# Decay exponents of the state-space scan by two row blocks of four heads, and the casts of the diagonals by group

**Trace summary.** The page is one execution under the profiler, slowest core; times in us unless marked ns, Lnnn a source line. Parts: engine busy times, 40 slices in busy tenths (PEclk is TensorE's granted clock), DMA queues, the critical chain, the costliest instruction groups (busy, mean ns, idle before and its releaser), DMA issues.

```text
span 3859.9 us, 81548 instructions; the slowest of 8 cores (3843.2 to 3859.9 us)
## 1 busy us (share of the span) xinstructions
PE 3591.3 (93%) x26672; PEld 1857.8 (48%) x26672; DVE 2241.0 (58%) x4449; ACT 1858.3 (48%) x4514; POOL 343.8 (9%) x711
## 2 busy tenths in 40 slices
PE   6768989999999999999999999999999999999997
PEld 3434545545545555555545544444444444445443
DVE  5646645756745656756656647465555657474641
ACT  4635636636635645745736724343343434343421
POOL 2211110100101001010000000000000000000000
PEclk9979999999999999999999999999999999999999
DMA  9966777665667567566576475646565656656464
GB/s 198 193 169 198 192 226 204 208 219 156 197 218 199 160 202 212 171 218 204 165 232 193 130 239 181 219 153 202 176 234 181 220 181 201 210 166 229 153 214 146
DMA packets 240153, 749.58 MB, mean 194 GB/s; under 512 B 31904, under 2 KB 51232, under 8 KB 239008
## 3 DMA queue, kind: packets, MB, share of 16 engines
q1 hardware_dynamic: 225920, 683.57, 53.9%
q0 software_dynamic: 13824, 60.79, 9.9%
HBM read 702.80 MB, written 126.35 MB: 215 GB/s over the span
## 4 chain that ended last, share of the span: by engine, by line
PE 71%; DVE 10%; issue 8%; ACT 6%; DMA 3%; POOL 1%; DVEq 0%; SPq 0%; ACTq 0%; POOLq 0%
PE ps L451 28%; PE ps L516 19%; PE ps L473 8%; PE ps L564 5%; PE ps L551 2%; ACT arena L993 2%; PE ps L437 1%; DVE sb_aT L1498 1%; DVE sb_mr L1383 1%; ACT sb_rl L1077 1%; DVE ps L1380 1%; DMA sb_aT<-convw 1%; PE ps L577 1%; PE ps L686 1%; PE ps L652 1%
## 5 line engine op out<-in xcount | busy, mean ns | idle before, releaser
L451 PE MATMUL ps<-sb_uTB,sb_wB 128*128 128x512 bf16 x4096 | 948.2, 383 | 12.7 <-DVE sb_hbuf L1147 11.5
L516 PE MATMUL ps<-sb_wB,sb_aT 128*128 128x512 bf16 x4096 | 943.0, 381 | 6.1 <-DVE sb_aT L1498 3.9
L451 PE MATMUL ps<-sb_uTA,sb_wA 128*128 128x512 bf16 x2688 | 623.1, 382 | 13.4 <-DVE sb_hbuf L1190 4.2
L451 PEld LDWEIGHTS ps<-sb_uTB,sb_wB 128*128 128x128 bf16 x4096 | 386.1, 99 | 461.7 <-issue 55.7
L516 PEld LDWEIGHTS ps<-sb_wB,sb_aT 128*128 128x128 bf16 x4096 | 387.4, 98 | 456.3 <-issue 37.3
L1498 DVE TENSOR_TENSOR sb_aT<-sb_rl,ps 128x512 bf16<-128x512 bf16 x512 | 341.7, 684 | 242.0 <-ACT sb_rl L1077 241.1
L451 PEld LDWEIGHTS ps<-sb_uTA,sb_wA 128*128 128x128 bf16 x2688 | 257.7, 98 | 311.4 <-issue 37.6
L993 ACT ACTIVATE arena<-ps,sb_negm 128x128 bf16<-128x128 f32 x512 | 180.9, 365 | 443.1 <-DVE sb_esk L1387 435.6
L1077 ACT ACTIVATE sb_rl<-ps 128x512 bf16<-128x512 f32 x512 | 298.8, 600 | 175.2 <-PE ps L451 123.9
L473 PE MATMUL ps<-sb_wA,arena 128*128 128x512 bf16 x1536 | 353.0, 383 | 9.6 <-DMA sb_wA<-wstream 6.1
L819 ACT ACTIVATE sb_junk<-ps 128x512 bf16<-128x512 f32 x256 | 149.5, 599 | 403.4 <-PE ps L473 320.3
(11 more groups left out here) (194 smaller groups left out, 4392.9 us busy)
## 6 DMA issues: line engine op xcount, KB each, us to landing
sb_wB<-wbf SPq DMA_DIRECT2D x480, 512.0 KB, 4.1
sb_wA<-wbf SPq DMA_DIRECT2D x400, 512.0 KB, 5.2
sb_hbuf<-x SPq DMA_DIRECT2D x64, 512.0 KB, 6.8
h<-sb_hbuf SPq DMA_DIRECT2D x64, 512.0 KB, 5.7
sb_hbuf<-h SPq DMA_DIRECT2D x128, 256.0 KB, 5.5
sb_hbuf<-h SPq DMA_DIRECT2D x64, 512.0 KB, 6.0
wbf<-wstream POOLq DMA_DIRECT2D x42, 512.0 KB, 7.9
sb_wA<-wstream POOLq DMA_DIRECT2D x32, 512.0 KB, 12.6
```

The lines of the kernel that those rows point to most:

```text
L451: m = e.matmul(bk, w3[:, f, j * 128:(j + 1) * 128], uT[:, f, :], start=(f == 0), stop=(f == 7))
L516: p = e.matmul(bk[c], aT[:, f, c * 128:(c + 1) * 128], w3[:, kk, :], start=(f == 0), stop=(f == 31))
```

**Timings so far.**

| what | value |
|---|---|
| time, median of 3 | 3870.47 us (3862.03 to 3871.8) |
| the profiled execution's own time | 3861.94 us |
| its span, slowest of 8 cores | 3859.9 us (3843.2 to 3859.9) |
| TensorE (PE) busy | 3591.3 us, 93% |
| TensorE busy in the first 240 us | 163.75 us |
| its weight loads (PEld) busy | 1857.8 us, 48% |
| VectorE (DVE) busy | 2241.0 us, 58% |
| ScalarE (ACT) busy | 1858.3 us, 48% |
| GpSimd (POOL) busy | 343.8 us, 9% |
| granted TensorE clock, slowest core | 0.980 |
| DMA | 749.58 MB, mean 194 GB/s |
| chain of waits, by engine | PE 71%, DVE 10%, issue 8%, ACT 6%, DMA 3% |

**Reference program.**

```python
# D_MODEL 1024, SEQ 4096, 32 heads of 64 in 8 groups of 4, state 128, chunks of 128
def rms_norm(x, w):
    return x * rsqrt(mean(x * x) + 1e-6) * w

def ssd_mixer(u, w_in, conv_w, conv_b, dt_bias, a_log, d_skip, norm_w, w_out):
    z, xbc, dt_raw = split(u @ w_in)
    xs, bmat, cmat = split(silu(causal_depthwise_conv(xbc, conv_w, conv_b)))   # width 4
    dt, a = softplus(dt_raw + dt_bias), -exp(a_log)
    for each chunk of 128 rows:
        cum = cumsum(dt * a)
        decay = exp(where(causal, cum[:, None] - cum[None, :], -inf))
        cb = cmat @ bmat.T                                    # per group
        y_intra = einsum(cb, decay, dt, xs)                   # per head
        y_inter = cmat @ state * exp(cum)
        state = state * exp(cum[-1]) + einsum(bmat, dt * exp(cum[-1] - cum), xs)
        y = y_intra + y_inter + d_skip * xs
    y = y * silu(z); y = y * rsqrt(mean over the group (y * y) + 1e-6) * norm_w
    return y @ w_out

def reference(x, ...):
    h = x
    for i in range(2):                    # layer 0: ssd_mixer, layer 1: sliding-window attention
        h = h + rms_norm(mixer_i(rms_norm(h, ...)), ...)
        h = h + rms_norm(square(relu(rms_norm(h, ...) @ w_up[i])) @ w_down[i], ...)
    return h
```

**Change tried.** The four products of the decay exponents become eight of 256 columns: a bank (2s + i) now holds the heads 2i and 2i + 1 over half s of the columns, so that the masked decays `MT` of the first two chunks are done after two of the four steps, and the products of chunks 0 and 1 wait for those two. The diagonals of groups 0 and 1 are loaded with a cast at the start; for each group of t = 0 GpSimd's queue casts the two diagonals of the group two further on into HBM, and SyncE's queue loads them from there, in t = 0 too. `RUNS` is another order of the same steps (only its first line is shown). Left out besides is the list of all counters.

```diff
--- before.py
+++ after.py
@@ -24,39 +24,39 @@
 
 
 RUNS = (
-    "PPPPPPPPXXPXXXXXXXPXXXXXXXXYXXYXYXXXYYXYYXXXXYXXXYYXXXXXXYXYYXYYXXYXXYXXYXXXYXXXXYXYXXYYXYXXYXYXXYYXYYXXYXXYXXXXXYYXYX"
...
+    "PPPPPPPPXXXPXXXXXXXXXXXXXXXXYXXYYXXXYYXYXXYXXYYXXXXXXYXXXYYXXYXYYXXYYXXXYXXXXYYXXXXXYYYYXXYYYYYXYXYXXYXYXXXXPXXXXXXYYY"
...
@@ -83,7 +83,6 @@
 NPR = 272
 C_ID = 0
 C_MASK = 128
-PAIRED = (0, 2, 1, 3)
 NCST = 256
 
 
@@ -338,7 +337,7 @@
 
         back_out = {"A": [count("back_outA%d" % i) for i in range(NA)],
                     "B": [count("back_outB%d" % i) for i in range(NB)]}
-        di_cast = count("di_cast")
+        g_cast = [count("g_cast%d" % i) for i in range(8)]
         cast_out = count("cast_out")
         cst_in, pcols_in, prep_in = count("cst_in"), count("pcols_in"), count("prep_in")
         wdt_in, matt_in, ind_in, bo_in = count("wdt_in"), count("matt_in"), count("ind_in"), count("bo_in")
@@ -356,6 +355,7 @@
         cs_in = [count("cs_in%d" % i) for i in range(2)]
         di_in = count("di_in")
         di_first = [count("di_first%d" % i) for i in range(2)]
+        di_early = [count("di_early%d" % i) for i in range(2)]
         pe = count("pe")
         init_v, init_a, init_p = count("init_v"), count("init_a"), count("init_p")
         ssa_set, sq_sum = count("ssa_set"), count("sq_sum")
@@ -364,8 +364,9 @@
         pn_mul, post_set = count("pn_mul"), count("post_set")
         relu_set, a_set = count("relu_set"), count("a_set")
         z_set, xr_act, xr_dve = count("z_set"), count("xr_act"), count("xr_dve")
-        cw_cast, cw_in = count("cw_cast"), count("cw_in")
+        cw_in = count("cw_in")
         cw_first = [count("cw_first%d" % i) for i in range(2)]
+        cw_early = [count("cw_early%d" % i) for i in range(2)]
         xc_set, xb_act = count("xc_set"), count("xb_act")
         xw_set = count("xw_set")
         g_set, e_set, mt_set = count("g_set"), count("e_set"), count("mt_set")
@@ -540,7 +541,7 @@
                         weights_done("A", wi)
                     yield
                 bk = [ps.take(E, "A", ("cv", t, g, i), (xc_set, (t, g, i))) for i in range(4)]
-                E.wait_ge(*((cw_in, (t, g)) if t else (cw_first[g % 2], g)))
+                E.wait_ge(*((cw_in, (t, g)) if t else ((cw_early if g >= 2 else cw_first)[g % 2], g)))
                 E.wait_ge(xr_dve, (t, g, "head"))
                 E.wait_ge(xr_act, (t, g, 2))
                 E.wait_ge(xr_dve, (t, g, 3))
@@ -589,10 +590,14 @@
                 E.wait_ge(cs_in[g % 2], (t, g))
                 for s in range(2):
                     bk = [ps.take(E, "A", ("R", t, g, 2 * s + i), (e_set, (t, g, 2 * s + i))) for i in range(2)]
-                    for i in range(2):
-                        rows = slice(64 * i, 64 * i + 64)
-                        m = e.matmul(bk[i], lhsG[rows, s * 128:(s + 1) * 128], rhsG[rows, s * T:(s + 1) * T], start=True, stop=True)
-                        pe.inc(m, ("R", t, g, 2 * s + i))
+                    for hh in range(2):
+                        ts = slice(hh * T + s * 256, hh * T + (s + 1) * 256)
+                        for i in range(2):
+                            rows = slice(64 * i, 64 * i + 64)
+                            m = e.matmul(bk[i][:, hh * 256:(hh + 1) * 256], lhsG[rows, hh * 128:(hh + 1) * 128], rhsG[rows, ts],
+                                         start=True, stop=True)
+                            if hh:
+                                pe.inc(m, ("R", t, g, 2 * s + i))
                     yield
                     yield
 
@@ -611,8 +616,8 @@
                 def intra(p):
                     bk = ps.take(E, "A", ("ya", t, g, p), (yi_set, (t, g, p, "sum")))
                     E.wait_ge(xb_act, (t, g, p))
-                    E.wait_ge(*((di_in, (t, g)) if t else (di_first[g % 2], g)))
-                    E.wait_ge(mt_set, (t, g, 3))
+                    E.wait_ge(*((di_in, (t, g)) if t else ((di_early if g >= 2 else di_first)[g % 2], g)))
+                    E.wait_ge(mt_set, (t, g, 2 * p + 1))
                     for cc in range(2):
                         c = 2 * p + cc
                         for j in range(4):
@@ -1250,7 +1255,10 @@
                     E.wait_ge(g_set, (t, g))
                     if last:
                         E.wait_ge(pe, ("ya",) + last + (1,))
-                    mt_set.inc(e.scalar_tensor_tensor(MT[:, PAIRED[j], :], Eb[j % 2], 1e30, Gm, ALU.min, ALU.mult), (t, g, j))
+                    hs, ts = slice(j % 2 * 2, j % 2 * 2 + 2), slice(j // 2 * 256, j // 2 * 256 + 256)
+                    mt_set.inc(e.scalar_tensor_tensor(MT[:, hs, ts], Eb[j % 2].rearrange("p (h t) -> p h t", h=2), 1e30,
+                                                      Gm[:, ts].unsqueeze(1).broadcast_to([128, 2, 256]), ALU.min, ALU.mult),
+                               (t, g, j))
                     yield
 
             def state(t, g, c):
@@ -1517,6 +1525,9 @@
                         for n, (rt, lt) in enumerate(((rhsG, lhsG), (rhsG2, lhsG2))):
                             ind_in.inc(e.dma_start(out=rt, in_=ind_d[:, 0:1024]), ("rhs", n), 16)
                             ind_in.inc(e.dma_start(out=lt, in_=ind_d[:, 1024:1280]), n, 16)
+                        cw_first[1].inc(e.dma_start(out=cwd2.rearrange("p a b -> p (a b)"), in_=cw_d[1]), 1, 16)
+                        for n, tile in enumerate((DI, DI2)):
+                            di_first[n].inc(e.dma_start(out=tile.rearrange("p j q -> p (j q)"), in_=di_d[n]), n, 16)
                     if 1 <= s < 5:
                         pre_chunk(("a", k), s - 1)
                     yield
@@ -1581,22 +1592,11 @@
                 u = U_CAST + 8 * (t - 2) + g
                 if U_CAST <= u < NU:
                     cast_out.inc(e.dma_start(out=wb_d[u], in_=ws_d[u]), u, 16)
-                if (t, g) == (0, 5):
-                    cw_cast.inc(e.dma_start(out=cwb_d.rearrange("g p f -> (g p) f"), in_=cw_d.rearrange("g p f -> (g p) f")), 0, 16)
-                if (t, g) == (0, 6):
-                    di_cast.inc(e.dma_start(out=db_d.rearrange("g p f -> (g p) f"), in_=di_d.rearrange("g p f -> (g p) f")), 0, 16)
-                for _ in range(5):
-                    yield
                 if t == 0:
-                    if last:
-                        E.wait_ge(pe, ("ya",) + last + (1,))
-                    di_first[g % 2].inc(e.dma_start(out=DI.rearrange("p j q -> p (j q)"), in_=di_d[g]), g, 16)
-                    if g < 7:
-                        if g:
-                            E.wait_ge(pe, ("cv", 0, g - 1, 3))
-                        cw_next = scan_set(0, g + 1)[6]
-                        cw_first[(g + 1) % 2].inc(e.dma_start(out=cw_next.rearrange("p a b -> p (a b)"), in_=cw_d[g + 1]), g + 1, 16)
-                for _ in range(8):
+                    q = (g + 2) % 8
+                    g_cast[q].inc(e.dma_start(out=cwb_d[q], in_=cw_d[q]), "cw", 16)
+                    g_cast[q].inc(e.dma_start(out=db_d[q], in_=di_d[q]), "di", 16)
+                for _ in range(13):
                     yield
 
             def ssd_b(t, g):
@@ -1827,15 +1827,18 @@
                                      (t, g, "r", i) if i == 0 else (t, g), 16)
                 for _ in range(9 - late):
                     yield
-                if t:
-                    E.wait_ge(pe, ("ya", t, g - 1, 1) if g else ("ya", t - 1, 7, 1))
-                    E.wait_ge(di_cast, 0)
-                    di_in.inc(e.dma_start(out=DI.rearrange("p j q -> p (j q)"), in_=db_d[g]), (t, g), 16)
-                if (t or g == 7) and (t, g) != (NT - 1, 7):
-                    E.wait_ge(pe, ("cv", t, g, 3))
-                    E.wait_ge(cw_cast, 0)
-                    cw_in.inc(e.dma_start(out=even_set[6].rearrange("p a b -> p (a b)"), in_=cwb_d[(g + 1) % 8]),
-                              (t, g + 1) if g < 7 else (t + 1, 0), 16)
+                if last:
+                    E.wait_ge(pe, ("ya",) + last + (1,))
+                    E.wait_ge(g_cast[g], "di")
+                    (di_in if t else di_early[g % 2]).inc(e.dma_start(out=DI.rearrange("p j q -> p (j q)"), in_=db_d[g]),
+                                                          (t, g) if t else g, 16)
+                nt, ng = (t, g + 1) if g < 7 else (t + 1, 0)
+                if nt < NT and (nt or ng >= 2):
+                    E.wait_ge(pe, ("cv",) + user_before(nt, ng) + (3,))
+                    E.wait_ge(g_cast[ng], "di")
+                    (cw_in if nt else cw_early[ng % 2]).inc(
+                        e.dma_start(out=scan_set(nt, ng)[6].rearrange("p a b -> p (a b)"), in_=cwb_d[ng]),
+                        (nt, ng) if nt else ng, 16)
                 for _ in range(8):
                     yield
 ```

(44 more changed lines are left out.)

**After the run.** The kernel needs nearly the same time, 0.26% more.

The changed kernel takes 3876.67 us (median of 11) beside 3870.47 us; the ratio is 1.0026, 95% interval [1.0015, 1.0037], so it is slower by some 10 us, which is small, but the interval leaves out 1.

What follows compares the result with a forecast made beforehand. TensorE, busy in 93% of the span, was taken to bound the kernel. Terms 14 + 6 + 4 - 6 = 18 us less gave 3870.5 to 3852 us, range 3828 to 3878.

Steps and rivals of the forecast that it cites:

- The order: Everywhere in the kernel: the lanes' changed order, priced by no row, widens the range and gets 4 us in favour.
- The wait for the convolution diagonals: First state-space row block: casts split by group remove TensorE's 13.1 us load wait and a smaller one, 14 us less.
- The strongest way to the other side: New order and small casts bring microsecond waits at a third of 64 groups; 13 us only move: 3885 us; slower 0.17.
- The earlier start of the products inside a chunk: State-space row blocks: needing two of four decay blocks relieves the bank wait at the convolutions, 6 us less for both.
- 256 more decay products and loads: State-space layer, 64 groups: eight half-width products instead of four; a tenth of a microsecond of loads per group costs 6 us.

Runs made afterwards that it cites:

- the casts alone: Kernel before with only the casts by group and early loads of the diagonals; old order, old decay products: ratio 0.9979 [0.9940, 1.0017].
- the decay part alone: Kernel before with only eight decay products of 256 columns and products inside a chunk waiting for two steps; old order, old casts: ratio 1.0000 [0.9988, 1.0013].

**Why the prediction was wrong.**

Forecast were 18 us less, 3852 us; by the ratio of the two kernels the change took 10 us more. The median of 3876.67 us lies just inside the stated range of 3828 to 3878 us, but on the other side of the time before. The main cause is the new order in which the four lanes of work follow one another.

- **The order, counted as 4 us in favour, cost some 13 to 17 us.** This is the step that failed: the prediction had no row for the order and gave it a gain. With both parts of the change kept and only the old order put back, the kernel took 0.9982 of the time before [0.9970, 0.9994]; with the new order 1.0026 [1.0015, 1.0037]. The difference, 0.0044 of 3870 us, is 17 us, by the two intervals some 6 us more or less; the traces of the two, compared for the same shares of TensorE's work, give 13 us. The kernel before with nothing but the new order of its attention layer took 1.0022 [1.0010, 1.0035] of its time, which is 8.5 us. The other 8 us stand in the last part of the scan (within row block t = 5 to the end of t = 7), 713.5 instead of 705.1 us for the same work. Only in row block 0 does the new order look like a gain, of 4 us (211.4 against 215.1 us with the old order), little more than what traces of one and the same code differ by there.
- **How the order costs.** Attention turns the probabilities on TensorE (L703 before, L708 after), VectorE copies them, and TensorE multiplies the copy with the values (L715, L720). The order says which work of the MLP (L451, L452) stands between. The same place of the layer on core 2, before (start, us, work, idle before):

```profile
2507.89 0.40 PE L703 MATMUL ps<-sb_ident_b,arena 128*128 128x128 bf16 x4
2508.12 3.62 PE L451 MATMUL ps<-sb_uTB,sb_wB 128*128 128x512 bf16 x16
2511.58 0.61 PE L727 MATMUL ps<-sb_ident_b,arena 128*128 128x128 bf16 x8
2513.38 0.39 PE L715 MATMUL ps<-arena 128*128 128x64 bf16 x8 [1.19 <-ACT arena L993]
2513.83 1.67 PE L451 MATMUL ps<-sb_uTB,sb_wB 128*128 128x512 bf16 x7
```

  and in the changed kernel:

```profile
2520.33 0.40 PE L708 MATMUL ps<-sb_ident_b,arena 128*128 128x128 bf16 x4
2520.56 1.89 PE L452 MATMUL ps<-sb_uTB,sb_wB 128*128 128x512 bf16 x8
2522.84 0.61 PE L732 MATMUL ps<-sb_ident_b,arena 128*128 128x128 bf16 x8 [0.39 <-DVE arena L1419]
2525.84 0.42 PE L720 MATMUL ps<-arena 128*128 128x64 bf16 x8 [2.39 <-ACT arena L998]
2526.48 3.16 PE L452 MATMUL ps<-sb_uTB,sb_wB 128*128 128x512 bf16 x7 [0.22 <-ACT arena L998]
```

  Eight MLP products stand between instead of sixteen, and TensorE waits 2.39 instead of 1.19 us. Then the same seven MLP products take 3.16 instead of 1.67 us: the granted clock of these stretches is 0.50 (1.2 GHz) against 1.00. Over the layer, TensorE's wait for the copied probabilities was, on this core before,

```profile
PE ps L715 <- DVE arena L1398: 25.1, 20, 2.9
```

  and 30.6 us after; a wait for a bank that ScalarE frees, ahead of the same products, rose from 3.9 to 5.5 us, while the MLP's wait for a bank that its last addition on VectorE frees fell from 11.5 to 7.4 us. In the first two thirds of the layer the sum is 10.1 us on core 6: 5.3 us more idle time, and 4.8 us more busy time for the same work at a mean granted clock of 0.98 instead of 0.99. A view of waits alone shows only the first half of this loss.

  In the scan it is several small waits and not one. TensorE's waits on core 2 from 1480 to 2240 us, changed kernel:

```profile
PE ps L552 <- DVE arena L1296: 4.5, 7, 1.4
PE ps L597 <- DVE arena L1242: 3.6, 6, 1.5
PE ps L565 <- ACT arena L902: 3.3, 9, 0.9
PE ps L597 <- DVE sb_uTA L1112: 2.5, 1, 2.5
```

  The same code with the old order:

```profile
PE ps L565 <- ACT arena L902: 4.9, 11, 0.9
PE ps L552 <- DVE arena L1296: 3.0, 7, 0.7
...
PE ps L597 <- DVE arena L1242: 1.3, 1, 1.3
...
PE ps L597 <- DVE sb_uTA L1112: 0.3, 1, 0.3
```

  The decay products wait for banks that VectorE frees (3.6 and 2.5 us against 1.3 and 0.3), the convolutions for the bank of the sums (4.5 against 3.0). That the order is the cause is shown, with the new decay products and casts in place; how the 8.4 us divide among these waits is read from one core and not tested line by line.
- **The wait for the convolution diagonals, counted as 14 us.** Right in kind, too large. The wait went, and with the casts alone row block 0 became 7.7 us shorter (222.4 to 214.7 us). The 13.1 us were read on the slowest core; on the other seven the same wait was 4.8 to 10.8 us. That part of it is paid back at the start is not shown: with the casts alone core 2 waits 4.8 us for the cumulative sums of the decay, but 3.0 us with the old casts and the new decay products too. The strongest way to the other side had named many small waits from the new order, which is near to what came, and a load that only moves to a later wait at no gain, which did not happen. Its 3885 us does not follow from its own terms: 1 us at a third of 64 groups is 21 us, which with no gain gives 3892 us.
- **The earlier start of the products inside a chunk, counted as 6 us.** Nothing. The changed kernel with the wait for all four decays put back took 3873.31 and 3874.91 us in two executions, 1.0020 and 1.0024 of the kernel before on the same chip, no more than the changed kernel's 1.0026. On core 2 of the changed kernel these products begin at least 1.1 us, and in the median 4.5 us, after the last of the four masked decays of their group is done. The prediction had itself read that TensorE names no such wait. The wait for the bank that these products free fell from 12.6 to 10.8 us in total on the slowest cores, less than other waits rose.
- **256 more decay products and loads, counted as 6 us against.** Nothing that can be measured: the decay part alone took 1.0000 [0.9988, 1.0013] of the time before, and as the earlier start gains nothing, no gain hides a cost of 6 us in it. The weight loads of these products were busy for 16.8 instead of 13.1 us in all, none of which shows in the time. The Trainium skill, page "TensorE: Matmul & The Clock Gate", section "Wait — 56ns, not 53.3ns?", puts the fixed cost of one more product at the full clock at about 2.5 ns; an estimate from that page is 256 x 2.5 ns = 0.64 us. By that figure the interval of this run agrees, as it cannot tell 0.64 us from nothing.

A point for reading: the profiled execution before, 3861.94 us, is at the low end of its executions (3862.03 to 3871.8 us for the first three), that of the changed kernel, 3883.18 us, at the high end. In the latter, cores 4 and 5 have a granted clock of 0.972 and 0.974, the other six 0.978 to 0.982. The difference of the two, 21 us, is twice the measured one; the ratios and the kernels with one part put back carry the sum, not the two spans.

**What to carry to other kernels.**

In a kernel whose one bound engine interleaves several lanes, a new order is a change of its own and has to be priced first: here it cost 13 to 17 us, more than either of the parts that the words of the change name brought. Comparing how long each kernel takes for the same share of the bound engine's work shows at once in which stage time was lost, and a stage in which no instruction was changed, here attention, points at the order. Loosening a wait gained nothing where the profile did not show the engine waiting for it. And a sum of waits can miss half of a loss: compare the busy time and the granted clock for the same work too.

The Trainium skill, page "Perfetto Trace Analysis", section "Optimization Strategy", advises to find the gaps on the most contended engine and what blocks them; by that rule the 25.2 us for the copied probabilities, the second largest wait of TensorE in the kernel before, was a place to look at before changing the order. The traces agree in part: with the new order this wait is 30.6 us, while half of attention's loss is busy time at a lower granted clock.

**What the runs showed of the hardware.**

- DMAs of one size and one queue landed after very different times. The 128 KB loads of the convolution diagonals for the second to sixth group took 9.3 to 18.3 us on the eight cores of the kernel before, that for the last group, issued behind two casts of 1 MB each, 26.4 to 34.6 us. TensorE waited 4.8, 4.9, 5.5, 9.3, 10.3, 10.6, 10.8 and 13.1 us for it. That the casts are the reason is not tested by itself, as splitting them also moved the load to SyncE's queue.
- Halving the width of a pair of products and doubling their number left the pair's work nearly unchanged: 50.6 us busy for 512 products of 256 columns (core 4 of the changed kernel) against 49.9 us for 256 of 512 columns (core 3 of the kernel before), the granted clock being 0.97 and 0.98 in these stretches. Their weight loads rose from 13.1 to 16.8 us.
- At one place of the attention layer the granted clock was 0.50 right behind a wait of TensorE of 2.39 us, and 1.00 behind the same wait of 1.19 us in the kernel before: seven MLP products of 512 columns took 3.16 us in the one and 1.67 us in the other.
